# Earlier output weights and reordered index, value and selection work in a two-layer decoder kernel

## The diff under test

SP issues pieces 2, 3 and 4 of the output weights one turn of its loop earlier, when the projections of group 6 are complete (`pe_z` 28), and pieces 5, 0 and 1 where 0 to 5 stood. PE takes the blocks in the order of pieces 2, 3, 4, 5, 0, 1, 6, 7. Experts 0 and 1 then wait for `pe_wo` 3 and 4.

In layer 1 the index products of tile 3 stand among the projections of tile 2. Of tiles 2 and 3, the third product is cut to its key half (256 columns), and the two value halves follow after all tiles, into banks 0 and 1, with ACT's copies of them; SP waits for them before it loads experts 0 and 1 of layer 1. On DVE the index sums of tile 3 alternate with twelve rounds of tile 2, and of tile 3's 16 rounds seven stand after tile 2's scaling, two in tile 3 and seven (one per step) in steps 3 to 9 of the attention.

The core of the diff (unchanged lines and renamed loop variables left out):

```diff
+WO_ORDER = (2, 3, 4, 5, 0, 1, 6, 7)
+WO_BLOCKS = tuple(c for n in WO_ORDER for c in (2 * n, 2 * n + 1))
...
             for g in range(G):
+                if g == G - 2:
+                    sp.wait_ge(sem("pe_z"), NT * (G - 1))
+                    for n in WO_ORDER[0:3]:
+                        load_wo(n)
                 if g == G - 1:
                     sp.wait_ge(sem("pe_z"), NT * G)
-                    for n in range(6):
+                    for n in WO_ORDER[3:6]:
                         load_wo(n)
...
-                sp.wait_ge(sem("pe_wo"), 5 + e)
+                sp.wait_ge(sem("pe_wo"), 3 + e)
...
+            sp.wait_ge(sem("pe_qkv"), NT + 2)
             for e in range(2):
                 load_expert(1, e, e)
...
-            def project(b, c):
-
+            def project(b, n):
+
+                c = WO_BLOCKS[n]
...
-                if tt == 3 and h == 0:
-                    pe.wait_ge(sem("qk_ev"), 9)
+                if tt > 2 and h == 0:
+                    pe.wait_ge(sem("qk_ev"), 3 * (tt - 2))
...
-                pe.wait_ge(sem("a_rel"), IH * (2 + tt // 3))
+                pe.wait_ge(sem("a_rel"), IH * min(tt + 2, NT - 1))
...
-                        last = mm(bank[b0 + i][:], hT[:, k, tt * P:(tt + 1) * P], (wq[0], wq[1], wkv)[i][:, k, :], k, KD)
+                        n = 512 if i < 2 or tt < 2 else KVH * HD
+                        last = mm(bank[b0 + i][:, 0:n], hT[:, k, tt * P:(tt + 1) * P], (wq[0], wq[1], wkv)[i][:, k, 0:n], k, KD)
...
-                        if tt < 2 and (i * KD + k) % 3 == 2:
+                        if tt < NT - 1 and (i * KD + k) % 3 == 2:
                             index(tt + 1, (i * KD + k) // 3)
                 if tt > 0:
                     turn_qk(tt - 1)
-            for h in range(IH):
-                index(3, h)
+            for tt in range(2, NT):
+                for k in range(KD):
+                    last = mm(bank[tt - 2][:, 0:KVH * HD], hT[:, k, tt * P:(tt + 1) * P], wkv[:, k, KVH * HD:], k, KD)
+                last.then_inc(sem("pe_qkv"), 1)
             turn_qk(NT - 1)
...
-                copy(V[:, tt, :], bank[b0 + 2][:, 256:512]).then_inc(sem("a_v"), 1)
+                if tt < 2:
+                    copy(V[:, tt, :], bank[b0 + 2][:, 256:512]).then_inc(sem("a_v"), 1)
                 act.drain().then_inc(sem("a_sqs"), 1)
                 if tt > 0:
                     turned_qk(tt - 1)
-                if tt == 0:
-                    rectify(2)
-            rectify(3)
+                if tt < 2:
+                    rectify(tt + 2)
+            for tt in range(2, NT):
+                act.wait_ge(sem("pe_qkv"), NT + tt - 1)
+                copy(V[:, tt, :], bank[tt - 2][:, 0:KVH * HD])
             turned_qk(NT - 1)
...
-                if tt == 0:
-                    take(1, 2)
-                if tt == 1:
-                    take(2, 2)
-                if tt == 3:
-                    for h in range(4):
-                        index(3, h)
+                take((1, 2, 2, 3)[tt], 2)
...
                 if tt == 1:
-                    take(2, ROUNDS - 4)
+                    for h in range(IH):
+                        index(3, h)
+                        take(2, 2 if h < 4 else 1)
+                    causal_rows(3)
                 if tt == 2:
-                    take(2, 2)
                     taken(2)
-            for h in range(4, IH):
-                index(3, h)
-            causal_rows(3)
+                    take(3, 7)
...
-                if u < 10:
-                    take(3, (0, 1, 1, 1, 2, 2, 2, 2, 2, 3)[u])
+                if 3 <= u < 10:
+                    take(3, 1)
```

More of the change, by code:

```diff
@@ L851, in project, with project_beside @@
                 tt, half = b // 2, slice(b % 2 * 512, b % 2 * 512 + 512)
[L852 to L860, removed]
+                return mm(bank[b][:], yT[:, c, tt * P:(tt + 1) * P], wo_piece(c // 2)[:, c % 2, half], n, CT)
+            beside_scan = [(2, n) for n in range(9)] + [(b, n) for n in range(CT - 2) for b in range(2)] + [
+                (2, n) for n in range(9, CT - 2)]
+            def project_beside(first_one, many):
+                for b, n in beside_scan[first_one:first_one + many]:
+                    if (b, n) == (2, 0):
                         pe.wait_ge(sem("d_zs"), G * NT)
-                    if (b, c) == (0, 0):
+                    if (b, n) == (0, 0):
                         pe.wait_ge(sem("d_gate.0"), count("d_gate.0", 2))
-                    project(b, c)
+                    project(b, n)
             def group(g, par, first, last, even):
@@ L911, in _ @@
             pe.wait_ge(sem("d_ad"), count("d_ad", G))
-            for n in range(CT // 2 - 2):
-                for c in range(2 * n, 2 * n + 2):
+            for n in range(0, CT - 4, 2):
+                for i in range(n, n + 2):
                     for b in (3, 5, 6, 7, 4):
-                        if (b, c) == (4, 0):
+                        if (b, i) == (4, 0):
                             pe.wait_ge(sem("a_ye"), count("a_ye", G * NT))
-                        last = project(b, c)
+                        last = project(b, i)
                 last.then_inc(sem("pe_wo"), 1)
@@ L921, in _ @@
                 for b in (2 * tt, 2 * tt + 1):
-                    for c in range(CT - 2 if b < 3 else CT - 4, CT):
-                        last = project(b, c)
+                    for n in range(CT - 2 if b < 3 else CT - 4, CT):
+                        last = project(b, n)
                 last.then_inc(sem("pe_wo"), 1)
```

## The computation

```python
# layer 0: Mamba-2 mixer; 8 groups of 4 heads, 4 chunks of 128 tokens
proj = h @ w_in                     # z, x, B, C, dt
...                                 # convolution, chunked scan over the groups
y = rms_norm(y * silu(z)) * norm_w  # per group
out = y @ w_out                     # 2048 -> 1024
# layer 1: sparse attention; 16 query heads, 4 key/value heads, 8 index heads
score = sum_h wi[h] * relu(qi[h] @ ki.T)      # token indexer, causal
idx = top_k(score, 128)                       # 128 keys for each query
out = softmax(q @ k[idx].T) @ v[idx] @ w_out  # q and k RMS-normalised per head
```

## Baseline

| | |
|---|---|
| median of 3 runs | 1405.31 us (1402.97 to 1406.29) |
| profiled execution, its own time | 1405.36 us |
| its span, first to last instruction | 1403.5 us |
| mean granted clock of PE | 0.925 of full |
| busy: PE, DVE, ACT, POOL | 85%, 46%, 26%, 14% |
| HBM traffic over the span | 212 GB/s |

### Its profile

How to read it: one execution, slowest core, us unless ns; L and a number is a source line. 1 busy time by engine, 2 the same in 40 slices (tenths; PEclk the granted TensorE clock), 3 DMA queues, 4 the chain that set the end, 5 groups by cost and what they waited for, 6 DMA issues and landing times.

```text
span 1403.5 us, 14541 instructions
## 1 busy us (share of the span) xinstructions
PE 1197.5 (85%) x4659; PEld 632.2 (45%) x4659; DVE 645.0 (46%) x1374; ACT 370.7 (26%) x937; POOL 190.8 (14%) x297
## 2 busy tenths in 40 slices
PE   4799999999999699948999829999889894699981
PEld 2356666666666354423444314434444443344430
DVE  1437668668667345462222150076375325222223
ACT  1224444434444120111111021121454432111110
POOL 2003222232232130001000030012100000100002
PEclk9899999999999899968999859999699996799996
DMA  9721992652631833786999556000720008699975
GB/s 348 261 90 42 327 290 93 224 183 72 230 135 43 317 121 129 300 322 255 418 421 421 214 202 196 0 1 0 191 109 0 1 0 327 252 412 421 421 293 211
DMA packets 100520, 291.14 MB, mean 207 GB/s; under 512 B 16800, under 2 KB 49872, under 8 KB 84192
## 3 DMA queue, kind: packets, MB, share of 16 engines
q1 hardware_dynamic: 79568, 241.46, 45.8%
q10 hardware_dynamic: 14832, 26.77, 5.4%
q0 software_dynamic: 6048, 22.02, 4.2%
HBM read 270.24 MB, written 27.85 MB: 212 GB/s over the span
## 4 chain that ended last, share of the span: by engine, by line
issue 37%; PE 35%; DMA 8%; SPq 6%; DVE 5%; POOL 4%; DVEq 2%; POOLq 2%; ACT 1%; ACTq 0%
PE bank L668 29%; DMA wts<-in_moe_w 5%; SPq L417 4%; DMA work<-in_ada_w 2%; PE bank L808 1%; DVE work L1558 1%; POOL work L647 1%; POOL work L658 1%; DMA work<-xn_rows,work 1%; DVE wts L1558 1%; SPq L421 1%; PE bank L964 1%; SPq L395 1%; POOL work L592 1%; PE bank L728 1%
## 5 line engine op out<-in xcount | busy, mean ns | idle before, releaser
L668 PE MATMUL bank<-wts 128*128 128x512 f32 (+1 forms) x1280 | 457.1, 510 | 4.7 <-DVE work L1558 4.7
L668 PE MATMUL bank<-wts,work 128*64 128x512 f32 (+1 forms) x1088 | 392.1, 620 | 37.7 <-DMA wts<-in_ssd_w_out 13.0
L668 PEld LDWEIGHTS bank<-wts 128*128 128x128 f32 x1280 | 240.0, 191 | 187.4 <-issue 169.4
L668 PEld LDWEIGHTS bank<-wts,work 128*64 128x64 f32 (+1 forms) x1088 | 148.2, 168 | 253.8 <-issue 241.1
L668 PE MATMUL bank<-work 128*64 128x512 f32 (+2 forms) x336 | 120.4, 581 | 17.3 <-DVEq L1891 15.2
L1558 DVE SCALAR_TENSOR_TENSOR work<-work,bank 128x256 f32<-128x256 f32 x58 | 24.3, 419 | 204.6 <-ACT work L1407 183.8
L1207 ACT ACTIVATE work<-bank 128x512 f32<-128x512 f32 (+1 forms) x120 | 62.8, 539 | 203.6 <-PE bank L668 138.2
L1558 DVE SCALAR_TENSOR_TENSOR work<-work 128x512 f32<-128x512 f32 (+5 forms) x129 | 95.0, 736 | 40.3 <-ACT work L1475 23.3
L1558 DVE SCALAR_TENSOR_TENSOR wts<-wts,cond 128x1024 f32<-128x1024 f32 x68 | 87.8, 1292 | 4.1
L1407 ACT ACTIVATE work<-bank 128x256 f32<-128x256 f32 x26 | 10.0, 385 | 245.8 <-PE bank L668 245.8
L668 PEld LDWEIGHTS bank<-work 128*64 128x64 f32 (+1 forms) x336 | 46.9, 177 | 60.3 <-issue 41.5
(11 more groups left out here) (210 smaller groups left out, 1276.5 us busy)
## 6 DMA issues: line engine op xcount, KB each, us to landing
wts<-in_moe_w SPq DMA_DIRECT2D x90, 1024.0 KB, 26.9
wts<-in_ada_w SPq DMA_DIRECT2D x10, 4096.0 KB, 14.0
work<-in_moe_w SPq DMA_DIRECT2D x24, 1024.0 KB, 24.3
wts<-in_ssd_w_in SPq DMA_DIRECT2D x16, 1024.0 KB, 10.4
slot_rows<-work ACTq DMA_DIRECT2D x26, 512.0 KB
xn<-in_moe_w SPq DMA_DIRECT2D x12, 1024.0 KB
wts<-in_ssd_w_in SPq DMA_DIRECT2D x16, 512.0 KB, 11.6
work<-running_sums ACTq DMA_DIRECT2D x32, 256.0 KB, 3.8
```

The costliest lines, as they stand in the source:

```text
L668: return pe.matmul(out, lhsT, rhs, start=(k == 0), stop=(k == n - 1))
```

## Expected

PE, busy 85% of the span, bounds the kernel; time is won where it waits or its clock is down. 7.5 + 2.5 + 2.4 + 6.4 + 4.4 = 23.2 us off 1405.36 gives 1382.2, called 1382, range 1374 to 1392.

## Measured

The edit saved 1.7% of the run time.

The changed kernel took **1382.33 us** (median of 4 runs, 1376.32 to 1383.93) where the kernel before took 1405.07 in the same comparison: ratio 0.9828, 95% interval 0.9805 to 0.9852. The forecast was 1382.0. The profiled execution took 1383.93 us with a span of 1382.2.

A forecast was written before the change was run, and what follows sets the result against it.

The forecast's parts named there:

- Part 1: Layer 0's output projection: earlier weight pieces start the second scan step 7.5 us sooner.
- the new wait: Layer 0, before the seventh output product: PE waits 6.4 us for a weight piece, in place of 13.0.
- bounds of 0 and 16.0: Limits on the gain from earlier output weights: nothing, or 16.0 us with no wait at all.
- rival C: Output weights' second batch comes without a wait, by sharing or because the 4 MB land sooner: 1374 us, chance 0.08.
- Part 2: Layer 1's projections: moved index products and held-back value projections let scores begin 2.5 us sooner, plus 2.4 from the clock.
- The price of an index product: Layer 1's third tile: each of eight index products among the projections costs 1.23 us, together 9.8.
- Every us by which that chain is later than 1003.7 counts in full: Layer 1: value projections cover the last tile's squares, sums, root and scaling; any lateness past 1003.7 us delays the scores.
- The clock term of 2.4: First scores of layer 1: full clock instead of 0.59 in 1009 to 1020 gains 2.4 us of 4.0.
- Rival D: Attention: short waits between value products and scores keep the clock at 1.2 GHz, slower at 1412 us, chance 0.03.
- Part 3: Layer 1's attention: nine of sixteen selection rounds leave it, gaining 6.4 us in waits and 4.4 in clock.
- The clock's term of 4.4: Attention: the two half-clock stretches behind the longest two waits go, gaining 4.4 us.
- B: Layer 1's projections: DVE becomes the bound and the moved rounds are paid there, at most 1397 us, chance 0.11.

The follow-up runs named there:

- e1: The kernel before with only the output weight pieces issued and used in the new order, layer 1 as it was: 1395.81 us.
- e3: The changed kernel with all sixteen selection rounds of the last tile back in the attention: 1396.08 us.
- e5: The changed kernel with the third and fourth tile's value projections not held back, key and value products whole again: 1392.61 us.
- e4: The changed kernel with the second batch of three weight pieces issued ahead of the 4 MB of conditioning weights, not behind them: 1375.30 us.
- e7: e4's kernel with two more selection rounds moved from the attention into DVE's wait for the first scores, and one moved from step 7 to 6: 1372.40 us.
- e10: e7's kernel with one idle product in PE's wait for the first exponentials: 1372.25 us in a single execution.
- e2: The changed kernel with the output weight pieces as before, so only the layer 1 projection and attention changes: 1388.11 us.
- e6: The changed kernel with sixteen idle products ahead of PE's wait for the seventh output product's weight piece: 1390.96 us.
- e9: The changed kernel with two idle products ahead of PE's wait for the seventh output product's weight piece: 1388.52 us in a single execution.

## Review

### Why the prediction was right, and which of its terms were off

**Part 1: 7.5 forecast, 8.77 measured** (9.00 in e1). Every step is in the rows: six products behind the gate at full clock, the scan of the first chunk, a new wait, three products at half clock (5.2 by the prediction's bound for half clock, 5.21 measured). The size that was off is the new wait: 6.4 forecast (5 to 7 as the sign of being right), 4.71 measured. It rested on the piece landing 14.95 us after the gate's start, as in the one trace of before. After the change it was 13.36 (474.22 - 460.86), and in e1, e3 and e5, which have the same loads, the waits were 4.32, 4.48 and 6.23. The forecast lies at the long end of what repeats. The 7.5 stood half a us above the prediction's own figure for half clock, 7.0; against that figure the miss is 1.8. The choice between bounds of 0 and 16.0 was decided by the order in the queue, and e4 confirmed it by reversing it: rival C's 1374 is nearly what came out, 1375.30, once the pieces do go first.

**Part 2: scores 2.5 sooner, 3.30 measured.** The price of an index product, 1.23, was exact, and the values took 7.07 for a forecast 7.2; the first turning was 0.4 us shorter than estimated (968.9 to 972.14), the second 0.1 shorter, the last 0.3 longer (999.23 to 1002.10). "Every us by which that chain is later than 1003.7 counts in full" was the step that could have failed: the prediction gave that chain no length, and it held with 0.1 us to spare (999.14 against 999.23), which is luck; e5 shows what it is worth, 7.57 us. **The clock term of 2.4 is the one that failed**: the clock fell again at the first scores (0.50 in 1005 to 1010), behind waits of 1.37, 0.34, 0.78 and 1.46 us. Up to the end of its first long wait behind the scores PE gained 0.54 us (17.49, 1026.34 - 1008.85, became 16.95, 1019.05 - 1002.10), and 0.37 of that is the wait itself, 2.10 and then 1.73; e3 has 2.10 again, so the 0.37 belong to the rounds, and **0.17 us are left for the clock**. The price itself was not far off: if the 1.0 us that e7's waits don't explain is put down to its clock of 0.91, and e10's 0.65 is added, a full clock there is worth some 1.6 us more, 1.8 in all (an estimate). What failed is the step "at full clock": nothing in the change took those waits away. Rival D had named that stretch as one in which the clock falls, for a larger loss.

**Part 3: 10.8 forecast, 11.03 measured.** Four of nine rounds on the path at 1.60 was right: the waits shortened by 1.95, 1.59 and 3.19, together 6.73 for a forecast 6.4, and the clock stayed at 1.00. The clock's term of 4.4 came out too: take the waits off the distances between the three rows, before and after, the last distance up to the end of the stage, and PE gained 2.95 us behind the first wait, nothing behind the second and 1.36 behind the third, 4.3 together, just where the clock had been 0.51 and 0.57. (0.54, 6.73 and 4.30 are the stage's 11.57.) By e3 the rounds alone did it. But the argument for the clock, that a wait of 2.43 had left it up, was less safe than it looked; the next section but one has the counterexamples.

The misses cancel: 1.3 and 0.8 us too little in the first and second part, 0.6 in the third (11.03 and the 0.37), 2.2 too much in the clock at the scores. That the sum came within 0.4 us is luck, and so is the median of 1382.33 for a forecast of 1382, since stages without any edit differ by 5 to 6 us between executions. The rivals: A falls by e1, B by e3, C holds only for e4's order, D did not come; the clock over 1000 to 1150 is 0.98.

### What to carry to other kernels

Ask of a queue what stands in front of the transfer that is waited for, not how many bytes are in flight: three loads moved past one of 4 MB were worth 6.7 us after the earlier issue had already given 8.8. A selection round or any other independent vector work costs its time where it stands just ahead of the step that the next engine waits for, and nothing where its own engine waits; find the second kind of place in the timeline and move it there. When work is moved out of a gap, check what chain ran under it, and leave a filler of the same length.

### What the runs showed of the hardware that was not expected

**The same short wait lowers the clock in one execution and not in another.** Behind the wait of 1.88 us in the attention the changed kernel, e2, e4 and e6 kept 1.00 and needed 141.41 to 141.46 us for the stage. e9 had the same waits (1.88 and 1.86), fell to 0.83 behind the first, and needed 144.28; e5 likewise 144.72. The window of e9 behind the first:

```profile
1038.00:1048.00 10.00, 9.18 (x40) 4.03 (x41) 2.95 (x10) 4.26 (x13) 0.00 (x0) 0.83 0.00 0
```

The wait of 2.43 us did the same at one and the same place: the clock behind it was 1.00 in the kernel before and 0.93 over 20 us in e3:

```profile
1060.00:1080.00 20.00, 18.02 (x80) 8.88 (x76) 11.86 (x32) 5.21 (x14) 0.00 (x0) 0.93 0.00 1
```

What decides between the two was not tried. A wait of this size is therefore worth its length and, in some executions, about 1.6 us more (half of e5's 3.28 us, for two such waits). The Trainium skill (TensorE: Matmul & The Clock Gate, Why this matters for your kernels) warns of idle gaps between bursts of matmuls, from a certain length on. The trace agrees for the waits of 4.71 and 13.00 us. The drops behind single waits of 1.88 and 2.43 us, and behind the row of short ones at the first scores, where none is above 1.46 us, came with gaps shorter than the page's; here the measurement decides.

**The landing of a piece varies by 2 us with the order unchanged**: 12.97 to 14.88 us after the gate's start in the changed kernel, e1, e3 and e5, and with six pieces issued together 14.95 and 14.42 (before, e2). The issue stood 0.36 us ahead of the gate's start both before and after. Whether the three pieces less in the batch explain the tendency stays open.
